# Level masks of the triangular inversion on GpSimd in a hybrid decoder layer

**Profile.** How to read it: one execution, slowest core, us unless ns; L and a number is a source line. 1 busy time by engine, 2 the same in 40 slices (tenths; PEclk the granted TensorE clock), 3 DMA queues, 4 the chain that set the end, 5 groups by cost and what they waited for, 6 DMA issues and landing times. The chain is left out here.

```text
span 1227.8 us, 13601 instructions; the slowest of 8 cores (1214.7 to 1227.8 us)
## 1 busy us (share of the span) xinstructions
PE 1093.2 (89%) x5303; PEld 780.2 (64%) x5303; DVE 796.0 (65%) x1151; ACT 608.7 (50%) x897; POOL 16.9 (1%) x21
## 2 busy tenths in 40 slices
PE   4589999989898989999799976899898998988995
PEld 3458787878686868888687743555555555555452
DVE  5457665656657543424541234798898988989995
ACT  6244444444444432323230222686766757668784
POOL 0003000000000000000000000000000000000000
PEclk9788888899999999999899996899999999999999
DMA  9216111111111132313334347699999999999995
GB/s 285 99 45 188 69 70 69 69 70 69 69 70 69 69 113 104 137 69 139 136 138 145 129 152 259 190 338 341 338 346 337 327 333 326 332 330 334 338 346 157
DMA packets 34582, 231.50 MB, mean 189 GB/s; under 512 B 4799, under 2 KB 5055, under 8 KB 7125
## 3 DMA queue, kind: packets, MB, share of 16 engines
q1 hardware_dynamic: 34519, 230.64, 55.1%
HBM read 230.08 MB, written 2.07 MB: 189 GB/s over the span
## 5 line engine op out<-in xcount | busy, mean ns | idle before, releaser
L1504 DVE TENSOR_TENSOR far_lo<-ffn_raw,far_hi 128x1024 fp32r<-128x1024 f32 x296 | 339.4, 1220 | 27.9 <-ACT far_hi L1498 27.9
L1498 ACT ACTIVATE far_hi<-ffn_raw 128x1024 fp32r<-128x1024 f32 x296 | 288.2, 1046 | 9.7 <-DMA ffn_raw<-in_ffn 5.7
L1440 PE MATMUL bank<-far_hi,h_parts 128*66 128x512 f32 x704 | 228.8, 396 | 24.5 <-DVE far_lo L1504 24.5
L325 PE MATMUL bank<-h_hi,w_hi 128*128 128x512 f32 x512 | 221.5, 433 | 21.1 <-DVE w_lo L468 10.3
L282 DVE TENSOR_TENSOR w_lo<-w_raw,w_hi 128x512 fp32r<-128x512 f32 x212 | 138.8, 692 | 108.3 <-ACT w_hi L276 107.8
L325 PE MATMUL bank<-h_lo,w_hi 128*128 128x512 f32 x512 | 206.4, 403 | 0.0
L325 PE MATMUL bank<-h_hi,w_lo 128*128 128x512 f32 x512 | 206.3, 403 | 0.0
L276 ACT ACTIVATE w_hi<-w_raw 128x512 fp32r<-128x512 f32 x212 | 127.1, 626 | 131.9 <-PE bank L325 69.3
L1440 PEld LDWEIGHTS bank<-far_hi,h_parts 128*66 128x66 f32 x704 | 96.3, 137 | 97.4 <-DVE far_lo L1504 35.1
L1440 PE MATMUL bank<-far_lo,h_parts 128*66 128x512 f32 x352 | 139.1, 395 | 0.0
L325 PEld LDWEIGHTS bank<-h_hi,w_hi 128*128 128x128 f32 x512 | 101.3, 198 | 40.0 <-DVE w_lo L468 10.3
(11 more groups left out here) (292 smaller groups left out, 1267.6 us busy)
## 6 DMA issues: line engine op xcount, KB each, us to landing
ffn_raw<-in_ffn SPq DMA_DIRECT2D x148, 1024.0 KB, 9.2
w_raw<-in_weights SPq DMA_DIRECT2D x62, 1024.0 KB, 5.3
x_t<-in_x_t SPq DMA_DIRECT2D x2, 1280.0 KB, 16.7
bias_rows<-bias_row SPq DMA_DIRECT2D x10, 149.0 KB
bias_tab<-bias_rows SPq DMA_DIRECT2D x10, 132.0 KB
x_t<-in_x_t SPq DMA_DIRECT2D x1, 1024.0 KB, 10.6
cst<-in_cst SPq DMA_DIRECT2D x1, 768.0 KB, 23.6
x_own<-in_x_own SPq DMA_DIRECT2D x1, 528.0 KB
```

The lines of the kernel that those rows point to most:

```text
L325: m = nc.tensor.matmul(PB[n % 2][:], a[:, s, c], b[:, k, :], start=(k == 0 and i == 0), stop=(k == KT - 1 and i == 2))
L1440: m = nc.tensor.matmul(acc[0:NQ, :], x, w, start=(k == 0 and i == 0), stop=(k == n - 1 and i == 2))
L1498: nc.scalar.activation(f_hi[:, q % FRING, :], far_half(q), ACT.Copy).then_inc(far_hi_done, 1)
L1504: nc.vector.tensor_tensor(f_lo[:, q % FRING, :], far_half(q), f_hi[:, q % FRING, :].bitcast(F32), ALU.subtract)\
```

**Timings so far.**

| | before |
|---|---|
| time, median of 2 runs | 1241.92 us (1233.14 to 1250.71) |
| profiled execution: time / span of its slowest core | 1229.58 us / 1227.8 us |
| spans of the 8 cores | 1214.7 to 1227.8 us |
| TensorE busy | 1093.2 us (89%) |
| VectorE busy | 796.0 us (65%) |
| ScalarE busy | 608.7 us (50%) |
| GpSimd busy | 16.9 us (1%), 21 instructions |

**Computes.**

```python
h = rmsnorm(x, norm1_g[l])
proj = jnp.einsum('bsd,dp->bsp', h, w_in[l])
...
a_mat = jnp.einsum('bhnid,bhnjd->bhnij', k_beta, k) * decay * (1.0 - eye)
t_mat = lax.linalg.triangular_solve(eye + a_mat, jnp.broadcast_to(eye, a_mat.shape),
                                    left_side=True, lower=True, unit_diagonal=True)
u = jnp.einsum('bhnij,bhnjd->bhnid', t_mat, v_beta)
w = jnp.einsum('bhnij,bhnjd->bhnid', t_mat, k_beta * jnp.exp(g)[..., None])
...
x = x + jnp.einsum('bsm,md->bsd', mix, w_out[l])
h = rmsnorm(x, norm2_g[l])
u = causal_dwconv(jnp.einsum('bsd,df->bsf', h, ffn_up[l]), ffn_conv[l])
```

**Change tried.** LT gets one buffer for each level. The mask of level 0 stays on VectorE. Those of levels 1 to 5 are multiplied by GpSimd, after its ten additions to the bias tables, as soon as ScalarE has copied the transposed A of the head; TensorE waits on a semaphore of GpSimd's for them.

```diff
-            LT = sb(c2, "dn_LT", [P, 2, SEQ])
+            LT = sb(c2, "dn_LT", [P, NL, SEQ])
...
-                    pe.wait_ge(lt_v, NL * h + lv + 1)
+                    pe.wait_ge(*((lt_p, (NL - 1) * h + lv) if lv else (lt_v, h + 1)))
                     if lv == 0:
                         pe.wait_ge(at_a, h + 1)
                     for c, d in zip(blocks(), halves()):
-                        m = nc.tensor.matmul(W[0][:, d], LT[:, lv % 2, c], part(B["T"][:, c], lv, 0), start=True, stop=True)
+                        m = nc.tensor.matmul(W[0][:, d], LT[:, lv, c], part(B["T"][:, c], lv, 0), start=True, stop=True)
...
-                def level_mask(lv):
-                    nc.vector.tensor_tensor(v3(LT[:, lv % 2, :]), v3(B["AT"][:]), c3b(K_LV + lv), ALU.mult).then_inc(lt_v, 1)
-
                 dve.wait_ge(at_a, h + 1)
-                level_mask(0)
+                nc.vector.tensor_tensor(v3(LT[:, 0, :]), v3(B["AT"][:]), c3b(K_LV), ALU.mult).then_inc(lt_v, 1)
                 pace("at")
...
                 for lv in range(NL):
                     if lv < NL - 1:
-                        level_mask(lv + 1)
                         side(lv)
...
                 for i in range(N_TAB):
                     nc.gpsimd.tensor_tensor(tab[:, i, :], tab[:, i, :], pad[:], ALU.add).then_inc(tab_v, 1)
+                pool.wait_ge(const_in, 16)
+                for h in range(DN_H):
+                    pool.wait_ge(at_a, h + 1)
+                    for lv in range(1, NL):
+                        nc.gpsimd.tensor_tensor(v3(LT[:, lv, :]), v3(B["AT"][:]), c3b(K_LV + lv), ALU.mult).then_inc(lt_p, 1)
```

More of the change, by code:

```diff
@@ L515, in program @@
             (g_rep, grow_ps, conv_v, conv_q, silu_a, sqr_a, sqr_q, zs_a, norm_ps, normq_ps, root_a, root_q, root_o, qk_n, qT_v,
-             tr_ps, vb_v, kdec_v, masks_v, decay_a, kk_ps, qk_ps, a_v, at_ps, at_a, lt_v, t_v, tt_ps, u_a, y_ps, y_a, d_ps,
+             tr_ps, vb_v, kdec_v, masks_v, decay_a, kk_ps, qk_ps, a_v, at_ps, at_a, lt_v, lt_p, t_v, tt_ps, u_a, y_ps, y_a, d_ps,
              u_v, qg_v, attn_v, ks_ps, rb_v, v_ps, vn_a, s_ps, s_v, o_ps, o_a, on_ps, o_v,
@@ L519, in program @@
                 "dn_", "g_rep grow_ps conv_kv conv_q silu_a sqr_k sqr_q zs_a norm_ps normq_ps root_k root_q root_o kT qT "
-                "tr_ps vb kdec masks_v decay_a kk_ps qk_ps a_v at_ps at_a lt_v t_v tt_ps u_a y_ps y_a d_ps "
+                "tr_ps vb kdec masks_v decay_a kk_ps qk_ps a_v at_ps at_a lt_v lt_p t_v tt_ps u_a y_ps y_a d_ps "
                 "u_v qg attn ks_ps rb v_ps vn_a s_ps s_v o_ps o_a on_ps o_v silu_q")
```

**Estimate beforehand.** In the levels TensorE was taken as busy without a gap while VectorE waits. Head 0's stop of 17 us plus 5 us in later heads gave 22 us on 1241.92: 1264 us, 8 times in 10 between 1250 and 1279.

**After the run.** New time over old: 1.0455, so slower.

| | before | after |
|---|---|---|
| median of the runs taken side by side | 1251.68 us (1230.19 to 1304.56, 10 runs) | 1299.26 us (1279.77 to 1340.67, 11 runs) |
| profiled execution: time / span of its slowest core | 1229.58 / 1227.8 us | 1282.57 / 1280.8 us |
| TensorE busy | 1093.2 us (89%) | 1115.8 us (87%) |
| VectorE busy | 796.0 us (65%) | 797.4 us (62%) |
| ScalarE busy | 608.7 us (50%) | 610.8 us (48%) |

The kernel became slower: the ratio of after to before is 1.0455, 95% interval [1.0371, 1.0538]. It is taken from executions in which no die was held at a lower clock than the other; the medians of the table hold all of them. VectorE has 30 instructions less and is as busy as before.

The account below looks back on a forecast made before the run.

Parts of the forecast that it names:

- The masks leave VectorE in time in which it would have waited: DeltaNet levels: the 30 masks of 0.69 us leaving VectorE were made while it would have waited; removing them shortens nothing.
- In head 0 GpSimd comes to the masks only after its ten table additions: Head 0, level 1: ten additions (14.62 us) precede GpSimd's masks, so TensorE stops up to 18 us; 17 us taken.
- VectorE's mask of level 0 ends 1.1 us later: Five later heads, level 0: VectorE's masks take 1.75 us, not 0.69, beside GpSimd; about 1 us a head, 5 in all.
- the slack: Level 0: VectorE's mask ends 0.4 us before TensorE needs it; VectorE idles 0.84 us before the T update.
- The strongest way to the other side: Over 2% slower (chance 0.40): VectorE held through GpSimd's five masks (7.3 us), 2.5 us a head, stop 18 us; about 1273 us.
- Nothing later takes the delay back: After head 0's stop: nothing later has slack to recover it; projections and feed-forward stage simply start later.

**Why the prediction was wrong.**

The prediction was 1264 us, 22 us over before and more likely within 2% than slower by more; the kernel came out 4.55% slower (interval 3.71% to 5.38%), about 50 us in the six DeltaNet heads. The main cause is that GpSimd's masks run at the same time as VectorE's work of level 0 and hold it up; this cost the five later heads 31 us on one core, about 19 of them in level 0 and about 12 by TensorE's lower clock behind it. With the same GpSimd products made but read by nobody the kernel lost 3.3%, about 41 us, and with the masks begun only after level 0 the later heads took 57.5 to 58.9 us, against 56.5 to 58.1 before and 61.9 to 64.8 with the change. The second cause is the order of GpSimd's program in head 0: it made that head 76.7 us long, and with its masks put ahead of the table additions it took 64 us on six of the eight cores and 60 on two.

- *The masks leave VectorE in time in which it would have waited, so nothing gets shorter.* Right. Levels 3 and 4 of the later heads, in which GpSimd no longer runs, took 3.67 us each, at a granted clock of 1.00, with VectorE's masks and without them. VectorE's busy time didn't even fall (796.0 to 797.4 us), since what was left on it got longer.
- *In head 0 GpSimd comes to the masks only after its ten table additions, and TensorE stops for 17 us.* The mechanism was right, and the stop was 15.6 us on one core and 17.4 us on the slowest. The whole loss in head 0 was larger, 19.3 us on the first of them, partly because of the clock: behind the stop TensorE's granted clock was 0.50, its products of a level took 1.97 us in place of 1.0, and level 1 lost 2.5 us beyond the stop itself. With head 0's masks put ahead of the additions, head 0 kept only the loss that the later heads have.
- *In a later head VectorE's mask of level 0 ends 1.1 us later, the split and the convolution stretch too, and beyond the slack that is about 1 us a head, 5 us in all.* This is the step that failed, by its size: 5.3 to 6.7 us a head on one core, 31 us in all. Three things were left out. First, the convolution's four taps are only 66 columns wide, and three of them took 0.98, 1.24 and 1.18 us in place of 0.25 to 0.29, while the fourth, which ran after GpSimd's last product, took 0.29: an instruction that is held waits for the rest of GpSimd's product, however short it is itself. Mask, split and taps together went from 2.55 to 7.27 us, and T was updated 3.8 us later. Second, the slack was read on a core whose granted clock was 0.81 in that stretch; on a core at 1.00, where TensorE is sooner done, VectorE waited only 0.23 us ahead of the update of T, not 0.84, and the 0.4 us by which its mask of level 0 came early were not there either (TensorE waited 0.17 us for it). Third, the clock: after TensorE's stop of 2.5 us level 1 ran at 0.50 and took 6.2 us in place of 3.7 in three of the five heads; in the other two it took 5.2, partly at 0.50. With ten spare matmuls put into that stop the clock stayed at 1.00, level 1 took 3.6 us, and a head was about 3 us shorter although it did more.
- *The strongest way to the other side: VectorE is held through all of GpSimd's five masks, at 2.5 us a head, and the stop is the full 18 us.* This is what happened in the later heads: GpSimd's five masks took 7.56 us, and T was updated 0.3 us behind the last of them. Its price was too small as well, since it had the clock in neither term.
- *Nothing later takes the delay back.* Held on the whole: of the 50.2 us that the heads lost on one core, 46.8 us were left at its end.

The Trainium skill, page "SBUF — State Buffer", section "Who interferes with whom", says that a VectorE instruction with two SBUF inputs contends with a GpSimd instruction that reads SBUF; the same page of the Trainium skill, section "Summary: rules for kernel authors", says that the one that issues second stands still until the first is done. The trace agrees: the mask and the split, with both inputs in SBUF, went from 0.69 to 1.75 us, and one product of GpSimd's, 1.23 us alone, took 1.5 us on the mean beside them, while the copies from PSUM (0.22 us) kept their length, as did the update of T with an operand in PSUM (0.42 us) beside GpSimd's additions in head 0 of the kernel before.

The Trainium skill, page "TensorE: Matmul & The Clock Gate", section "Part 1: The HAM clock gate (the "warmup" mystery)", describes a TensorE clock that is held at 1.2 GHz when the engine has been idle and let up to 2.4 GHz by activity. The trace agrees with the granted clock of 0.50 behind the stops of 15.6 and 2.5 us, and with 1.00 where the stop of 2.5 us was filled.

**What to carry to other kernels.**

Work that is moved to an engine because it stands idle must be placed against what runs beside it: list which VectorE instructions fall into GpSimd's stretch and have their operands in SBUF (here one with a single tensor operand was held too), and add to each the rest of a GpSimd instruction, not a share of its own length. When an engine gets a second job, read its program in order and ask what stands ahead of it. And price a stop of TensorE from rows that show its clock after a stop, not by the length of the stop alone.

**What the hardware showed that was not expected.**

- A stop of 2.5 us, with one of 1.2 us shortly before it, was followed by a granted clock of 0.50, and in three of the five later heads of one core it cost about as much again as it lasted (2.55 us in level 1 and 0.6 in level 2). Spare matmuls whose result nobody reads gave that back. It did not follow every time: with head 0's masks put ahead, on two of the eight cores the same two stops in head 0 (1.0 and 2.5 us) left the granted clock at 1.00 and level 1 at 3.6 us, and on a third core they were followed by 0.50 and 6.2 us.
- VectorE's short instructions were hit hardest in proportion: a TENSOR_SCALAR over 66 columns, with one tensor operand, went from 0.25 to 0.98 us beside GpSimd, and a SCALAR_TENSOR_TENSOR over 66 columns from 0.29 to 1.24.
- GpSimd is slowed too, but less: five products took 6.18 us where VectorE stood idle and 7.56 us beside it. Ten additions on 66 partitions took 12.22 us alone, so a product on 128 partitions costs the same as one on 66, about 1.23 us.
